# A residual add moved in VectorE's order, and a norm's weight multiplied in by ScalarE

## What was changed

The two parts of the residual, which stood behind the small reciprocals and around the first of the row products, now stand around the dots of `feed(i, "p")`, ahead of the reciprocals. The multiply with `dn_norm` on VectorE is left out; the weight is loaded as one column over the partitions (64 values, twice), and ScalarE's copy of the transposed rows uses it as its scale, since there the elements of a head lie on the partitions.

```diff
-            dnn = sb("dn_norm_sb", [P, HD])
+            dnn = sb("dn_norm_sb", [P, 1])
...
-                act.dma_start(dnn[:, :], row(a["dn_norm"][0], HD)).then_inc(s["const_in"], 16)
...
+                    for c in range(2):
+                        act.dma_start(dnn[c * HD:(c + 1) * HD, :], a["dn_norm"][0].rearrange("(d o) -> d o", o=1)).then_inc(s["const_in"], 16)
...
                     act.wait_ge(s["dnT_ps"], i + 1)
-                    ac.activation(dnT[:, :, 0:r], bank[5][:, :].rearrange("p (c t) -> p c t", c=4)[:, :, 0:r], ACT.Copy).then_inc(s["dnT_sb"], 1)
+                    ac.activation(dnT[:, :, 0:r], bank[5][:, :].rearrange("p (c t) -> p c t", c=4)[:, :, 0:r], ACT.Copy,
+                                  scale=dnn[:, 0:1]).then_inc(s["dnT_sb"], 1)
...
                         v.reciprocal(am[:, 0, :], am[:, 5, :]).then_inc(s["prob_sum"], 1)
+                    if before:
+                        residual(i - 1, P, 0)
                     feed(i, "p")
+                    if before:
+                        residual(i - 1, P, 1)
 
                     dve.wait_ge(s["rn_sqrt"], i + 1)
...
                     dve.drain()
-                    if before:
-                        residual(i - 1, P, 0)
                     for n, b, f in ((1, 5, rn[0:r, 2, DH:16]), (2, 5, gt[0:r, 11, :]), (0, 4, gt[0:r, 10, :]),
                                     (3, 5, gt[0:r, 0, :]), (4, 4, gt[0:r, 1, :]), (5, 5, gt[0:r, 7, :])):
                         v.tensor_tensor(hd(rows[0:r, n, :]), hd(bank[b][0:r, :]), bc(f, HD), ALU.mult)
-                        if before and n == 0:
-                            residual(i - 1, P, 1)
...
                     v.tensor_tensor(hd(dn[0:r, :]), hd(bank[0][0:r, :]), bc(rn[0:r, 2, 0:DH], HD), ALU.mult)
-                    dve.drain()
-                    v.tensor_tensor(hd(dn[0:r, :]), hd(dn[0:r, :]),
-                                    dnn[0:r, :].rearrange("p (o d) -> p o d", o=1).to_broadcast([r, DH, HD]), ALU.mult)
                     dve.drain()
                     v.tensor_tensor(dn[0:r, :], dn[0:r, :], zs[0:r, :], ALU.mult).then_inc(s["dn_ready"], 1)
```

More of the change, by code:

```diff
@@ L1281, in _ @@
                 act.wait_ge(s["consts"], 1)
-                act.wait_ge(s["const_in"], 16 * (6 + 1 + TAPS + AH))
+                act.wait_ge(s["const_in"], 16 * (5 + 2 + 1 + TAPS + AH))
                 ac.activation(neg_a[:, :], neg_a[:, :], ACT.Exp)
@@ L1538, in _ @@
                 dve.wait_ge(s["consts"], 1)
-                dve.wait_ge(s["const_in"], 16 * (6 + 1 + TAPS + AH))
+                dve.wait_ge(s["const_in"], 16 * (5 + 2 + 1 + TAPS + AH))
                 def x_norm(i, r):
```

## The program it belongs to

```python
def delta_branch(...):
    ...
    o, s_new = gated_delta_rule(q, k, v, g, beta, s0.astype(jnp.float32))
    o = rmsnorm(o, dn_norm) * jax.nn.silu(z.reshape(B, L, DN_HEADS, DN_DV).astype(jnp.float32))
    return o.reshape(B, L, DN_WIDTH).astype(qkv_raw.dtype), conv_new, s_new

def hybrid_mixer(...):
    ...
    out = jnp.concatenate([att, dn], axis=-1) @ w_out

def decoder_layer(...):
    mix, ... = hybrid_mixer(rmsnorm(h, norm_mix), ...)
    h = h + mix
    h = h + peer(rmsnorm(h, norm_ffn), peer_wq, keys1, keys2, peer_u, peer_v)
```

## The kernel as it stood

| what | value |
|---|---|
| time, median of 3 runs | 4042.47 us (4028.69 to 4062.37) |
| profiled execution | 4045.98 us, its span 4044.2 us |
| mean granted clock of TensorE | 0.906 |
| PE busy | 3307.2 us (82%) |
| VectorE (DVE) busy | 2920.8 us (72%) |
| GpSimd (POOL) busy | 1860.8 us (46%) |
| ScalarE (ACT) busy | 1014.2 us (25%) |
| DMA | 1258.20 MB, mean 311 GB/s |

### One profiled run, no edit

The page is one execution under the profiler, slowest core; times in us unless marked ns, Lnnn a source line. Parts: engine busy times, 40 slices in busy tenths (PEclk is TensorE's granted clock), DMA queues, the critical chain, the costliest instruction groups (busy, mean ns, idle before and its releaser), DMA issues.

```text
span 4044.2 us, 45028 instructions
## 1 busy us (share of the span) xinstructions
PE 3307.2 (82%) x16154; PEld 2623.7 (65%) x16154; DVE 2920.8 (72%) x5957; ACT 1014.2 (25%) x2464; POOL 1860.8 (46%) x1503
## 2 busy tenths in 40 slices
PE   5567998988888867865578999998985999889967
PEld 3556888888777857664456776776863667556633
DVE  0423286989898799968997986986886557774784
ACT  1114243333324132417721221221310110000013
POOL 3100003343446645655566665664555455553561
PEclk8668999999999888987888999999997999999988
DMA  6733438787879978999799999998999799998993
GB/s 173 243 125 114 157 136 307 271 325 269 332 255 344 382 273 298 352 358 348 277 347 353 397 387 358 399 356 329 376 395 386 284 354 386 397 397 327 398 354 127
DMA packets 433624, 1258.20 MB, mean 311 GB/s; under 512 B 61271, under 2 KB 178551, under 8 KB 405738
## 3 DMA queue, kind: packets, MB, share of 16 engines
q0 software_dynamic: 209232, 762.41, 50.2%
q1 hardware_dynamic: 209786, 421.53, 28.8%
q10 hardware_dynamic: 14384, 71.40, 4.5%
HBM read 1194.11 MB, written 86.15 MB: 317 GB/s over the span
## 4 chain that ended last, share of the span: by engine, by line
PE 27%; DMA 15%; DVE 8%; POOL 1%; ACT 1%; SPq 1%; issue 1%; DVEq 0%; ACTq 0%; POOLq 0%
PE pbank L2082 19%; DMA v_blocks<-in_peer_v_dram 7%; DMA g_ffn_sb<-in_peer_v_dram 4%; PE pbank L2111 3%; DMA expert_rows<-in_peer_v_dram,slot_data 3%; DVE expert_rows L424 2%; PE pbank L2049 2%; PE pbank L2066 2%; DVE late_sb L2356 2%; DVE late_sb L2345 2%; POOL expert_rows L362 1%; DMA expert_rows<-in_peer_u_dram,slot_data 1%; DMA w_chunks<-spread_weights 1%; PE pbank L2117 1%; SPq L1970 1%
## 5 line engine op out<-in xcount | busy, mean ns | idle before, releaser
L362 POOL DMA_INDIRECT expert_rows<-in_peer_u_dram,slot_data x1088 | 1477.1, 1358 | 1739.5 <-DVE slot_data L424 991.9
L424 DVE CUSTOM_DVE_ANT_0 expert_rows<-expert_rows,c_three 128x1024 f32<-128x1024 f32 x1088 | 1289.2, 1222 | 216.8 <-DMA expert_rows<-in_peer_u_dram,slot_data 204.6
L2082 PE MATMUL pbank<-v_blocks,w_chunks 128*128 128x512 f32 x2112 | 966.4, 614 | 135.5 <-DMA w_chunks<-spread_weights 63.5
L2082 PEld LDWEIGHTS pbank<-v_blocks,w_chunks 128*128 128x128 f32 x2112 | 645.8, 310 | 404.0 <-issue 181.9
L2345 DVE SCALAR_TENSOR_TENSOR late_sb<-expert_rows,slot_data,late_sb 128x1024 f32<-128x1024 f32 x320 | 411.8, 1287 | 133.6 <-DMA expert_rows<-in_peer_v_dram,slot_data 126.1
L362 POOL DMA_INDIRECT expert_rows<-in_peer_v_dram,slot_data x320 | 331.7, 1036 | 278.0 <-DVE late_sb L2345 238.9
L2066 PE MATMUL pbank<-late_sb 128*128 128x128 f32 x1536 | 224.1, 297 | 104.1 <-ACT late_sb L2196 99.2
L2066 PEld LDWEIGHTS pbank<-late_sb 128*128 128x128 f32 x1536 | 208.4, 208 | 143.6 <-issue 135.4
L2356 DVE TENSOR_TENSOR late_sb<-slot_rows,iota 128x1024 f32<-128x1024 f32 x192 | 229.4, 1220 | 95.6 <-ACT slot_rows L2188 70.1
L2196 ACT ACTIVATE late_sb<-late_sb,slot_rows 128x128 f32<-128x128 f32 x768 | 243.6, 392 | 96.6 <-DVE late_sb L2356 88.1
L992 PE MATMUL mbank<-cT_sb,w_ring 128*128 128x128 f32 x1536 | 189.7, 288 | 28.0 <-DMA w_ring<-relaid_weights 28.0
(11 more groups left out here) (428 smaller groups left out, 4756.6 us busy)
## 6 DMA issues: line engine op xcount, KB each, us to landing
w_ring<-relaid_weights SPq DMA_DIRECT2D x168, 1024.0 KB, 8.1
v_blocks<-in_peer_v_dram SPq DMA_DIRECT2D x196, 512.0 KB, 13.5
w_chunks<-spread_weights SPq DMA_DIRECT2D x54, 768.0 KB, 24.4
spread_weights<-weight_stage ACTq DMA_DIRECT2D x12, 2048.0 KB, 10.2
spread_weights<-late_sb ACTq DMA_DIRECT2D x12, 2048.0 KB, 10.7
late_sb<-relaid_weights ACTq DMA_DIRECT2D x20, 1024.0 KB, 9.2
expert_rows<-in_peer_u_dram,slot_data POOLq DMA_INDIRECT x1088, 9.2
w_ring<-in_w_in_dram SPq DMA_DIRECT2D x9, 1024.0 KB, 9.1
```

The lines of the kernel that those rows point to most:

```text
L362: nc.gpsimd.indirect_dma_start(rows[:, n % RING, :], None, u_tab if kind == "u" else v_tab, bass.IndirectOffsetOnAxis(ap=idx[:, at:at + 1] ...
L424: nc.vector.tensor_tensor_reduce(out=rows[:, n % RING, :], in0=rows[:, n % RING, :], in1=c[:, i % 3, :], scale=1.0, scalar=0.0, op0=ALU.mu ...
L2082: m = t_.matmul(bank[2 * i + b][:, :], w[:, i * P:(i + 1) * P, r], block[:, b * 512:(b + 1) * 512], start=(e == 0), stop=(e == NK - 1))
```

## On the chip

Run time stayed within half a per cent, up by 0.3%.

The changed kernel takes 4059.3 us (median of 20 runs, 4042.09 to 4074.51), the kernel before 4046.28 us in the runs beside it (20 runs, 4028.21 to 4063.07). The ratio is 1.003 with a 95% interval of 1.0018 to 1.0042: 7 to 17 us slower, 13 us by the medians. Runs of either kernel lie over 30 us apart, so a difference this small shows only over many runs.

The account below looks back on a forecast made before the run. In the mixer half it took TensorE as busiest, fed by an almost gapless VectorE. Gains of 4 + 1.5 (norm's weight) + 3 (residual), about 8 us, gave 4035 us, range 4018 to 4052.

Parts of the forecast that it names:

- TensorE waits in this stretch for VectorE: Mixer half: TensorE waits 30.1 us over seven tiles for the residual, 34.7 us over five for the normed delta-net rows.
- TensorE would be let go earlier: Tile at 530 us: attention transposes released about 3.8 us earlier, near 530.8 instead of 534.6.
- the row products end no earlier: Tile at 530 us: last row product ends near 537.0 either way; only about 1.1 of 3.8 us kept.
- the term for the residual's move: Residual ahead of reciprocals and three row products: 0.5 us a tile gained, 3 us over seven, allowing for late out-products.
- VectorE works almost without a gap: Mixer half, ending near 1815 us: VectorE almost always working, feeding TensorE, the busiest engine.
- The counter-case: Tiles with out-products last: reciprocals and three products follow the wait; 2 us a tile, 14 lost, about 4051; no separate chance.
- The norm's weight: Multiply leaves VectorE's chain, 0.77 us a tile: about 4 us off the path in five tiles, 1 to 2 us elsewhere.
- the new scale: ScalarE's copy of the transposed rows: keeps its shape, only gets a scale for each partition; no cost stated.

## Review

### Why the prediction was wrong

The main cause: the change moved the second part of the residual, which waits for the output projection's last matmuls, ahead of about 3 us of VectorE's work (the reciprocals and three row products) that TensorE needs next. In tiles where the projection ends later than the work that VectorE has ahead of the second part, VectorE used to do those 3 us while TensorE finished; now it waits first and works after. The residual's move alone made the kernel slower by a ratio of 1.0033 (1.0016 to 1.005), as the whole change did (1.003, 1.0018 to 1.0042), and TensorE's wait for the row products rose from 0.9 to 19.8 us over seven tiles, while its wait for the residual fell only from 30.1 to 16.4.

What the prediction had right: before the change TensorE waits in this stretch for VectorE, whose order sets when the transposes of the attention's probabilities and then those of the row products can start. That TensorE would be let go earlier was right too, in the tiles where VectorE comes late: in the tile at 530 us its wait for the residual went from 3.70 to 0.87 us. The release came 2.8 us earlier there, counted from the start of the attention scores, and not 3.8 as forecast, since the residual's first part (0.69 us) moved ahead as well. It gained little because the row products end no earlier, as the prediction said: TensorE's transposes of them started 0.9 us earlier, and by the first Gram product (a product of the transposed rows with each other) nothing of that was left, 30.9 us after the first matmul with the gates against 31.0 before.

The step that failed is the term for the residual's move: "I take 0.5 us a tile, 3 us over seven" gained. One tile, where VectorE comes last, was taken for all seven, with a remark that in some the out-products (the matmuls of the output projection) come late. In the trace after the change VectorE stands waiting for them in four of seven, and with the residual's move alone in three. In the three other tiles of the trace after the change, the last row product moved by 0.3 us or less against the start of the attention scores; in the four it came 1.0, 0.7, 3.0 and 3.1 us later, 7.8 us. Sorted so, TensorE's two waits together fell by 1.3 us in the three tiles (the residual's from 21.1 to 13.2, the row products' from 0 to 6.6) and rose by 6.5 us in the four (from 9.0 to 3.1, and from 0.9 to 13.2). The balance is a loss of 5.2 us where a gain of 3 was forecast. That VectorE works almost without a gap was misread too: before the change it was busy 1167 of the 1485 us from 330 to 1815 us.

The counter-case that the prediction named, work that follows the wait instead of filling it, 2 us a tile over seven and a time near 4051 us, is what happened, though with 3 us in two tiles, about 1 in two, and none in three. That its 14 us lie near the measured 13 is in part chance: the tiles add up to 7.8 us, and a lower clock, which the prediction did not name, adds to them. It should have been the likeliest case: in the trace before, the out-products end 1.9, 3.8 and 3.0 us after VectorE starts on the reciprocals in three of the seven tiles, and 0.8 us after in the tile at 530 us itself. A wait of VectorE is not the sign to look for, as it had only one there, 0.28 us in the tile at 1240 us: the reciprocals and three products covered the rest. The sum also started from 4042.47 us, the median of three runs, where 20 runs gave 4046.28; about 4 us of the miss are that.

The Trainium skill, "Perfetto Trace Analysis", section "Tensor Engine Instruction (MATMUL, LD_WEIGHTS)", says of VectorE's and ScalarE's execution queues that they are strictly first in, first out. The traces agree: with both parts put ahead of the dots (VectorE's dot products with gathered rows), VectorE stood idle for 6.22 us at the second part in one tile, though the dots right behind it did not need it, and the kernel took 1.0087 of the time (1.0054 to 1.012).

The waits rose by 5.2 us and the time by 13 (7 to 17). A part of the rest is time in which TensorE does the same work at a lower granted clock. In the tile at 1240 us it was 1.00 in the stretch behind the row products before, and 0.83 after, behind the new wait of 3.26 us, and the same 92 matmuls took 1.6 us more (windows over time, the columns are the stretch, its length, the engines' busy us with instructions, the clock, DMA share and GB/s; the first is of before, the second of after):

```profile
1263.20:1271.89 8.69, 8.67 (x92) 8.21 (x93) 7.80 (x13) 5.44 (x13) 5.07 (x4) 1.00 0.83 280
```

```profile
1266.88:1277.17 10.29, 10.29 (x92) 9.67 (x93) 7.78 (x13) 3.75 (x9) 6.38 (x5) 0.83 0.79 318
```

A share of 1.00 is the upper of the two levels, 2.4 GHz, and 0.83 is a stretch that ran partly at the lower one, 1.2 GHz. From TensorE's first matmul with the gates to its first Gram product, waits and clock together, the seven tiles take 11.1 us longer in the trace of the whole change (241.3 against 230.2), 6.8 us longer with the residual's move alone and 9.0 with both parts put behind the dots; with the first part's or the norm's move alone it is 1.1 and 3.4. Of the 11.1 us, 5.2 are the two waits, and 5.8 come between the first transposes of the row products and the first Gram product, the same work in every kernel: 42.9 us over the seven tiles before (0.7 of them small waits), at a granted clock of 0.85 to 1.00, and 48.7 after, at 0.76 to 0.80 in six of the seven. Of the other kernels, it took 47.3 us with the residual's move alone and 47.1 with both parts behind the dots, but 43.2 and 43.0 with the first part's or the norm's move alone; with both parts put ahead of the dots, where TensorE waits 59.2 us for the row products, it took 54.2 us at a clock of 0.64 to 0.76. So in these seven traces the slower stretch goes with the second part's new place, and grows with the wait for the row products; no run set the clock apart from the wait. The rest, up to the measured 13 us, is within the interval and was not told apart.

The norm's weight was forecast at 5.5 us gained (4 on the path, 1.5 besides). With the weight moved alone the kernel measured 0.9999 of before (0.9985 to 1.0013, from 6 us faster to 5 us slower): no gain is to be seen, and one of 5.5 us lies just inside the interval. The traces suggest that the term was too large. From the delta rule's new values to TensorE's transposes of the normed rows, the fifth and the seventh tile of prompt rows got 0.7 to 0.8 us shorter with the weight moved alone, as forecast, but the first four stayed at 32.7 to 33.0 us. In the trace before, TensorE's wait ahead of these transposes is ended by ScalarE's key scores in the first three of them, and there a shorter chain on VectorE moves nothing.

### What to carry to other kernels

On an engine that works in order, moving a wait forward releases its waiter earlier only where the engine itself is late; where the awaited work is late, everything behind the wait loses its cover. So before an instruction with a semaphore wait is hoisted, ask in each repetition which of the two ends last, and what the engine would do during the wait: compare the end of the awaited work with the end of the work that would stand ahead of the wait. In this kernel the products that TensorE needed next were better ahead of the wait than behind it. A shorter wait in one row of the profile is worth only what the next row on the same engine doesn't take back: here one wait fell by 13.7 us and the next one rose by 18.9.

### What was not expected of the hardware

ScalarE's copy did not keep its price. Its rows by form before and after (line, engine, operation, count, busy us, mean ns, idle before):

```profile
L1506 ACT ACTIVATE x_and_h<-mbank 128x512 f32<-128x512 f32 x8 | 4.6, 581 | 6.3 <-PE mbank L1206 6.3
```

```profile
L1507 ACT ACTIVATE x_and_h<-mbank,dn_norm_sb 128x512 f32<-128x512 f32 x8 | 5.4, 672 | 10.6 <-PE mbank L1206 10.6
```

The prediction gave the new scale no price. With a scale of its own for each partition the same copy of 128x512 takes 91 ns more (672 against 581). The Trainium skill, "ScalarE: Activation LUTs", section "What ACT_TABLE_LOAD costs", gives about 93 ns for each operand that points to one value per partition, and the trace agrees. Eight tiles make 0.7 us of it, which is below what the times can show.
